# Staged expert weights in DRAM laid out with a row pitch of 8448 bytes in place of 8192

## What was changed

The tensors `wst` get 4224 columns of bf16 (8448 bytes a row), of which the first 4096 are used. Before, the 128 rows of a unit lay against each other in DRAM, and a conversion's output was one stretch of 1 MB, written in packets of 32 KB; after, each row of 8192 bytes is a stretch of its own, 256 bytes from the next, and a packet ends with a row. The conversions' order and issue points, their source, and the 8 KB rows that the later loads write in SBUF stay as they are.

```diff
@@ build_pass
-    wst = [[nc.dram_tensor("wst%d_%d" % (l, u), [128, 4096], BF16).ap() for u in range(3 * len(STAGED))]
+    wst = [[nc.dram_tensor("wst%d_%d" % (l, u), [128, 4224], BF16).ap()[:, 0:4096] for u in range(3 * len(STAGED))]
            for l in range(DEPTH)]
```

## The program it belongs to

```python
def reference(x, ...):
    for l in range(DEPTH):                                  # DEPTH = 2, D_MODEL = 1024
        mix = hybrid_mixer(x, w_in[l], ...)                 # gMLP chunks of 128, causal conv of width 31, projections
        x = layer_norm(DEEPNORM_ALPHA * x + mix, ln1_g[l], ln1_b[l])
        ffn = grouped_moe(x, w_router, router_bias, w_gate[l], w_up[l], w_down[l])
        x = layer_norm(DEEPNORM_ALPHA * x + ffn, ln2_g[l], ln2_b[l])
    return x

# grouped_moe: 16 SwiGLU experts (1024 -> 512 -> 1024), each token goes to 2 experts of one group of 4
h = silu(t @ w_gate[e]) * (t @ w_up[e])
out = sum over the two chosen e of gate_e * (h @ w_down[e])
```

## The kernel as it stood

| what | value |
|---|---|
| time before, median of 3 runs | 1834.97 us (1828.82 to 1840.68) |
| profiled execution: its own time, span of its slowest core (core 3) | 1823.51 us, 1822.0 us |
| spans of the eight cores | 1783.6 to 1822.0 us |
| busy share of the span: PE, DVE, POOL, ACT | 73%, 46%, 35%, 32% |
| packets and bytes: queue 0 (software), queue 1 (hardware) | 34560, 164.11 MB; 30156, 116.42 MB |
| mixer of layer 0: first conversion issued at, last block's work until about | 66 us, 500 us |
| mixer of layer 1: stretch; last conversion issued at | 900 to about 1350 us, 1222 us |
| 600 to 860 us (experts of layer 0): DMA share, GB/s | 0.99, 207 |
| 300 to 400 us and 400 to 470 us: DMA share | 0.81, 0.38 |
| ScalarE's cast L881 waits for an x1b store, 900 to 1290 us, core 3 | 6.4 us, once |
| DVE L1187 waits for an x1d load, 900 to 1290 us: core 3; core 0; core 5 | 2.9 us; 13.0 us; 19.8 us |
| GpSimd's time on one issue of a conversion; of a direct w_in load (both medians) | 0.51 to 0.59 us; 0.60 us |

### One profiled run, no edit

How to read it: one execution, slowest core, us unless ns; L and a number is a source line. 1 busy time by engine, 2 the same in 40 slices (tenths; PEclk the granted TensorE clock), 3 DMA queues, 4 the chain that set the end, 5 groups by cost and what they waited for, 6 DMA issues and landing times.

```text
span 1822.0 us, 29467 instructions; the slowest of 8 cores (1783.6 to 1822.0 us)
## 1 busy us (share of the span) xinstructions
PE 1325.3 (73%) x9566; PEld 951.9 (52%) x9566; DVE 834.3 (46%) x1985; ACT 582.8 (32%) x916; POOL 639.3 (35%) x760
## 2 busy tenths in 40 slices
PE   2998989989517767788348986999872667669920
PEld 2777767766304544555137764777641445446510
DVE  5454655464522322435245657566463223123337
ACT  3353444434102222232124543454320212123325
POOL 4233224224332533434123332342252333334423
PEclk9899989998658987899669988999885788789965
DMA  9999998942959999999549998775076999999674
GB/s 185 154 128 147 132 143 107 117 96 40 164 117 221 223 217 201 210 207 171 136 105 119 112 131 162 112 116 132 20 128 110 246 213 207 230 233 183 124 215 199
DMA packets 65156, 283.08 MB, mean 155 GB/s; under 512 B 17502, under 2 KB 19030, under 8 KB 49612
## 3 DMA queue, kind: packets, MB, share of 16 engines
q0 software_dynamic: 34560, 164.11, 60.7%
q1 hardware_dynamic: 30156, 116.42, 21.0%
q10 hardware_dynamic: 256, 0.20, 0.1%
HBM read 333.82 MB, written 135.17 MB: 257 GB/s over the span
## 4 chain that ended last, share of the span: by engine, by line
PE 47%; DMA 20%; DVE 14%; issue 11%; ACT 3%; POOL 3%; DVEq 1%; another core or an unknown queue 0%; SPq 0%; POOLq 0%; ACTq 0%
DMA arena<-x1b,tcol 16%; PE ps L536 10%; PE ps L751 5%; PE ps L608 4%; PE ps L582 4%; PE ps L706 4%; PE ps L709 4%; PE ps L486 3%; PE ps L488 3%; DVE arena L1050 3%; DMA x1d<-arena,tcol 2%; DVE rsc L1053 2%; POOL lnr L1581 2%; PE ps L694 2%; PE ps L515 2%
## 5 line engine op out<-in xcount | busy, mean ns | idle before, releaser
L1806 POOL DMA_INDIRECT x1d<-arena,tcol x96 | 153.3, 1597 | 377.4 <-ACT arena L994 231.9
L536 PE MATMUL ps<-arena 128*128 128x256 bf16 (+1 forms) x2108 | 243.3, 278 | 0.0
L536 PEld LDWEIGHTS ps<-arena 128*128 128x128 bf16 x2108 | 206.0, 100 | 31.5
L706 PE MATMUL ps<-arena 128*128 128x384 bf16 (+1 forms) x1024 | 166.1, 307 | 27.2 <-DVE arena L1053 18.1
L1581 POOL TENSOR_TENSOR lnr<-lnmv,mhalf 128x1 f32<-128x1 f32 x66 | 84.1, 1274 | 263.4 <-DVE lnmv L1046 232.8
L1053 DVE TENSOR_TENSOR arena<-arena,ps 128x384 bf16<-128x384 f32 x128 | 70.6, 553 | 215.7 <-PE ps L709 197.6
L709 PE MATMUL ps<-arena 128*128 128x384 bf16 (+1 forms) x1024 | 164.9, 305 | 1.8 <-issue 1.8
L694 PE MATMUL ps<-identb,arena 128*128 128x128 bf16 x768 | 63.1, 245 | 139.4 <-DMA arena<-x1b,tcol 138.9
L582 PE MATMUL ps<-arena 128*128 128x512 bf16 x528 | 134.1, 399 | 21.6 <-DVE arena L1050 21.5
L983 ACT ACTIVATE arena<-ps 128x384 f32<-128x384 f32 x128 | 62.9, 491 | 241.6 <-PE ps L706 223.9
L706 PEld LDWEIGHTS ps<-arena 128*128 128x128 bf16 x1024 | 100.9, 100 | 73.3 <-issue 32.8
(11 more groups left out here) (185 smaller groups left out, 2189.6 us busy)
## 6 DMA issues: line engine op xcount, KB each, us to landing
arena<-wst SPq DMA_DIRECT2D x48, 1024.0 KB, 19.9
x1d<-arena SPq DMA_DIRECT2D x33, 512.0 KB, 18.4
arena<-x1d SPq DMA_DIRECT2D x33, 512.0 KB, 9.1
wst<-w_gate POOLq DMA_DIRECT2D x16, 1024.0 KB, 21.4
wst<-w_up POOLq DMA_DIRECT2D x16, 1024.0 KB, 24.9
wst<-w_down POOLq DMA_DIRECT2D x16, 1024.0 KB, 34.1
arena<-w_gate POOLq DMA_DIRECT2D x16, 1024.0 KB
arena<-w_up POOLq DMA_DIRECT2D x16, 1024.0 KB, 29.7
```

The source lines that it names most:

```text
L536: ins = pe.matmul(ps[:, bank, q * 256:q * 256 + n], M.Dk[cc][:, k, :], M.hb[b % 2][:, cc, k:k + n], start=k == 0, stop=k == CW - 1)
L706: ins = pe.matmul(ps[:, pg, 0:n], Wg[:, k, fc * 128:(fc + 1) * 128], xg[:, k, 0:n], start=k == 0, stop=k == 7)
L1806: pool.indirect_dma_start(out=x1d, out_offset=bass.IndirectOffsetOnAxis(ap=tcol[:, q:q + 1], axis=0), in_=yo_b[n % NYO], in_offset=None, b ...
```

## Timing with the edit

The changed kernel took 1832.14 us (median of 20 runs) where the kernel before, run beside it, took 1839.18 us (median of 20). So the change is faster by half a per cent, clear of noise and small. The time spreads by more than that from run to run with the same program, so single profiled executions (1823.51 us before, 1823.23 us after) do not show the gain in their spans. It has to be looked for inside them, core by core.

What follows compares the result with a forecast made beforehand. The prediction took TensorE to bound the mixers, with DMA costing time only where a transfer comes too late. From 1835 us it took 9 us for two waits and 2 us for what follows, giving 1824 us, range 1802 to 1843 us.

Steps and rivals of the forecast that it cites:

- The mechanism: Mixer stages: 32 KB conversion packets hold an engine while 4 KB x packets wait; packets a quarter as long bring turns sooner.
- the step on the sum: Whole kernel: 9 us off for layer 1's chain waits on transfers and 2 us for what follows, 1835 to 1824 us.
- The step on the landing time: Both mixers: loads and stores of x should land in perhaps half the time; an x1 store took 28.1 us before.
- the two pieces: Layer 1's mixer: two chain pieces on transfers, 5.99 and 2.77 us; removing both gives 9 us.
- Layer 0: Layer 0's mixer: no such wait stands in the chain; conversions end later, using 400 to 470 us at DMA share 0.38.
- The way to the other side: Mixers: conversions slower by half hold up GpSimd, 2 us in each of 14 blocks, 1863 us; chance 0.13 for over 1% slower.
- The issues of the conversions: GpSimd: issuing conversions costs about 0.6 us at either number of packets.

## Review

### Why the prediction was right, and where its steps were off

The prediction was 1824 us, 11 us less than the 1834.97 us known then, or 0.6%, as the likeliest case within 1%. Measured were 1832.14 us against 1839.18 us as medians of all runs, with a ratio of 0.9947, that is 0.53% less (0.29 to 0.77%), or 9.7 us. The mechanism was the one that the prediction named; that the size came out so close is in part luck, as the step on the sum shows.

**The main cause.** Conversions written in packets of 8 KB no longer hold up an x1 store for as long as those of 32 KB, and so SyncE's queue, which must see that store landed before it loads the next tile, is not blocked for nearly 50 us in layer 1's mixer. Six kernels were compared core by core, three with each size of packet in layer 1. In the three whose layer 1 writes packets of 32 KB (the kernel before, one with gaps between groups of four rows, one with the pitch in layer 0 alone), 10 of 24 cores had an engine waiting for an x load or an x1b store in that mixer. Their time from the issue of the last `w_in` load to the gates of layer 1 (the stretch, below) was 498.0 to 510.0 us, mean 503.7; the other 14 took 494.3 us on average, so a core with the wait takes 9.4 us more. Not all of that is the wait. The waits themselves are 4.4 to 12.5 us, 7.1 on average, and the two cores with the longest stretches, 509.4 and 510.0 us, both of the kernel with gaps, also ran at a granted clock of 0.81 from 968 to 986 us, where core 2 had 1.00. Without these two the difference is 7.9 us for waits of 6.3. In the three with packets of 8 KB there (the changed kernel, a dense one with the rows written in stripes, one with the pitch in layer 1 alone), no core of 24 had such a wait, and the mean is 494.4 us. Over all 24 cores the difference is 498.2 - 494.4 = 3.8 us, with standard errors of 1.1 and 0.4 us if the cores count as independent (each group comes from three executions); without the two cores at the low clock it is 2.7 us.

**Which cores.** SyncE's longest wait for a store was 41.5 to 50.7 us on 8 of those 10 cores, and 25.0 and 29.6 us on the other two; on the 14 without an engine's wait it was at most 28.3 us, and 17.4 to 22.7 us on the 24 cores with packets of 8 KB. So it is one late store in some cores, not a longer time for every transfer. The timelines show which: in layer 1 every core has a store that goes out 26 to 28 us ahead of the next four conversions. With packets of 8 KB it had landed after 24.5 to 28.0 us, before those conversions or within 0.2 us of their issue. With packets of 32 KB it had never landed by then. On 14 cores it landed 1 to 5 us into them, after 28.9 to 32.4 us; on the other ten it took 41.5 to 75.1 us, and these are the ten with an engine's wait. I read this as a store that is still under way when the next conversions come and then shares the engines with them too; no run that moves the conversions' issue points was made to test it.

**Packets, not addresses.** With the tensors dense and only the order of the rows changed, so that packets have 8 KB, the kernel took 0.9963 of the time of before (0.9925 to 1.0001) and had none of the waits. With unused bytes after every four rows and packets of 32 KB it took 1.0026 (0.9988 to 1.0063) and five cores had them. The two intervals overlap, so it is the waits, not the times, that tell the packets from the addresses.

**The step on the landing time** said that x loads and stores would land in half the time in both mixers. That was too much. As means of the eight cores' medians, stores in layer 0 went from 30.2 to 21.0 us, a third less, and in later runs, kernel against kernel on the same chip, from about 23 us with packets of 32 KB to 18.5 with packets of 8 KB, a fifth less. Loads did not land sooner at all: 13.7 us before and 14.9 after in layer 0, 7.6 and 11.6 in layer 1. In layer 1 the median store did not move either (18.8 and 19.1 us). What fell there is the longest wait: 48.6 us on core 3 before, 20.1 us on core 7 after. The prediction looked at medians where the path hung on the worst case. The reading behind it, that an engine turns to the other queue only after a whole packet, fits the packet records: a conversion's packet of 32 KB took 4.41 us on average, one of 4 KB in the x queue 0.22 us. The Trainium skill says the same ("DMA: Bandwidth & Descriptors", section "Queues, rings and completion order"): an engine goes round its queues packet by packet. Longest waits that went from 23 to 51 us on the cores of the kernel before down to 17 to 22 us after the change agree with it; the turns themselves are in no row. (The page counts a packet as several descriptors, and that it is what the profile records as one packet is shown by no run here.)

**The sum** took 5.99 + 2.77 us from the chain of the slowest core and 2 us for what follows, 11 us in all. For a core that has the waits, 7.9 to 9.4 us is what was measured, so the price was about right. What it left out is that the slowest core is not the only one that counts. In the profiled execution of before, core 3 (1822.0 us) had the waits and core 0 (1819.1 us) had not, so taking them away alone would have shortened that execution by 2.9 us and not by 9. That the kernel gained nearly what the chain of one core held is luck to that extent.

In all three kernels with packets of 32 KB in layer 1 the slowest core was one with the waits. If each core's own waits are taken off its span, the slowest core ends about 3, 12 and 5.5 us sooner, 7 us on average. That is an estimate from three executions, and it supposes that a wait saved is saved to the end. For gains beyond the two pieces the prediction pointed to a stretch of core 3 (1100 to 1200 us) in which TensorE was busy for 82.62 us of 100; the mean of the eight cores in it is 87.2 us before and 87.2 after, so that figure showed no loss that the change could give back. The mean over the cores of the timed executions points to about 4 us: with dense tensors and rows written in stripes it was 1794.2 us against 1798.2 before, with the pitch in layer 1 alone 1800.5 against 1804.1 (standard error of each difference about 2.7 us); with gaps and packets of 32 KB it was 1798.2 against 1798.2, with the pitch in layer 0 alone 1803.2 against 1804.1. Each of these differences is within its noise.

**What stays open.** 0.53% of 1839 us is 9.7 us (5.3 to 14.2 us by the interval). The traces account for 2.7 to 3.8 us as a mean over the cores, and for some 7 us of the slowest core by the estimate above. That the missing waits make up the whole gain is not shown: no other kernel without them was faster than the one before by an amount clear of noise. With packets of 8 KB in dense tensors the ratio was 0.9963, with the pitch in layer 1 alone 0.9991 (0.9941 to 1.0040), and with the conversions left out 1.0019, each with 0.3 to 0.5% to either side.

**Layer 0** was said to have nothing to gain, and nothing speaks against that: with the pitch in layer 0 alone the ratio was 0.9990 (0.9950 to 1.0029), which does not exclude a few us, but no engine waited for an x transfer there with either size of packet, though SyncE's longest waits for a store fell from 26 to 42 us down to 15 to 18 us. The conversions did land later, as expected (`w_down`, mean of the eight cores' medians, in 37.0 us instead of 35.8, in layer 1 in 37.3 instead of 30.2), and no engine waited over 0.8 us for one in the mixers.

**All there was to gain.** With the conversions left out but for three, the stretch in layer 1 had a mean of 495.4 us, no less than the 494.4 us with packets of 8 KB, and the kernel took 1.0019 of the time of before (0.9989 to 1.0050). I had put 10 to 40 us on that, and it was nothing: with a DMA share of 0.92 in 300 us of layer 0's mixer TensorE was busy for 282.67 us, with a share of 0.19 for 283.09 us, at the same granted clock of 0.94. That this kernel came out no faster than the kernel before, although it has none of the long waits, is the strongest point against the account above, since 4 us lie just outside its interval. A part may be the clock: the mean over its cores was 1797.2 us against 1798.2, at a mean granted clock of 0.840 against 0.841, and 0.001 of clock is worth about 2 us (from the slope in the last section). The rest is not explained.

**The way to the other side** named in the prediction, GpSimd held up by slower conversions, did not come, but the margin has shrunk: three cores now wait 0.5 to 0.8 us for the sixth conversion back, where none did. The issues of the conversions cost GpSimd 0.53 to 0.61 us, as the prediction had it. A kernel that wrote the two halves of the rows one after the other, by which a conversion took 45 us, shows the price of slow conversions: GpSimd stood for 315.7 us on the slowest core, and the kernel took 2146.47 us (median of five runs, 2106.89 in the fastest).

### What to carry to other kernels

Where bulk transfers share the DMA engines with small ones that something waits for, look at the longest landing and at the issuing queue's own waits, not at the median landing or the DMA share, and cut the bulk into smaller packets if one late small transfer blocks a queue that works in order. Check what the smaller packets do to the number of engines and to the issuing engine before anything else. Look also at what is issued while the small transfer is under way: here the store that landed after 24.5 to 28.0 us was done before the next conversions came, and the one that needed a little longer could take up to 75 us. A gain found on the slowest core's chain counts for the kernel only down to the next slowest core that does not have it.

### What the runs showed of the hardware that was not expected

A conversion written in 256 packets by a walk with an outermost size of 2 landed in 45 us at a DMA share of 0.40, against medians of 21 to 34 us for those in 32 packets at a share of about 0.9, and GpSimd's issue of a fourth began only after the first had landed, with no semaphore in between.

The granted clock of a core's TensorE in layer 0's mixer takes one of two courses. On some cores it stands at 0.81 for most of 160 us, in most of them from 156 to 160 us on and in some from 257 to 259 us on; the others have 1.00 there (2.4 GHz) with short dips to 0.50 (1.2 GHz). Windows view of the changed kernel, 128 to 290 us, core 0 and core 2:

```profile
128.00:290.00 162.00, 148.37 (x1108) 110.85 (x1114) 90.62 (x265) 71.34 (x108) 51.25 (x85) 0.95 0.98 138
```

```profile
128.00:290.00 162.00, 152.12 (x1020) 112.30 (x1018) 84.42 (x260) 63.45 (x96) 42.62 (x73) 0.81 0.91 140
```

At 0.81 the core gets through 1020 matmuls where it does 1108 at 0.95, with the engine equally busy before (27.43 and 27.38 us of 28 from 100 to 128 us, both at clock 1.00). The cores with it reach the gates of layer 0 at 537 to 545 us, the others at 526 to 529. Four of the eight cores had it in the changed kernel, none in the kernel before or in the one with dense tensors and rows written in stripes, and four in the kernel without conversions, where core 0 shows 0.82 at a DMA share of 0.14. It is therefore not the work of the conversions. Over the cores of the timed executions the span falls by 17 to 22 us for each 0.01 of mean granted clock, which is why half a per cent could be seen only in many runs, or in one stretch of the kernel. Even there it has to be looked for: with gaps and packets of 32 KB two cores had 0.81 again at the start of layer 1's mixer.
